# mLSTM gate columns carried in the score products, and rotated q with both halves of two heads on one set of partitions

### What is the reference?

```python
# attention: 8 heads, 128 plain and 64 rotary dimensions
q_pe = apply_rope(q_pe, ...)   # [x1*cos - x2*sin, x1*sin + x2*cos]
k_pe = apply_rope(k_pe, ...)   # one k_pe for all heads
s = einsum('bqhd,bkhd->bhqk', qn, k_nope) + einsum('bqhr,bkr->bhqk', qp, k_pe)
...
# mLSTM: 4 heads of 512, inner width 2048, q, k, v by 4x4 blocks on the diagonal
q = blockdiag_proj(xc, w_q); k = blockdiag_proj(xc, w_k); v = blockdiag_proj(xm, w_v)
qkv = concatenate([q, k, v], -1)
ig = qkv @ w_ig + b_ig
lf = log_sigmoid(qkv @ w_fg + b_fg)
s = einsum('bhid,bhjd->bhij', q, k) * w_intra
```

### What was edited?

In attention the rotated q of a group of four heads is laid out so that one set of 128 partitions holds both halves of two heads: partitions 0 to 63 the first half of the rotary dimensions and 64 to 127 the second, 32 partitions of each for either head. The shared key is spread the same way, in two versions with zeros for the other head. A head's rotary part is then one product per block of queries. The rotation writes this layout with four operations on 64 partitions in place of two on 128.

In the mLSTM the product with the gate columns is left out. GpSimd copies the chunk's 8 gate columns behind each half of the transformed q, so that the score products, 264 and 136 columns wide in place of 256 and 128, also make the gates' contribution. VectorE adds it up once per head, when it takes the scores out of the bank.

```diff
--- before.py
+++ after.py
@@ -203,7 +203,7 @@
             cqT = v(RC, S)
             ckvT = v(RC, S)
             kpe = v(2, S)
-            kpe_of = v(HEADS_PER_ROPE, 2, S)
+            kpe_of = v(2, S)
             rt = v(2, 2, S)
             qpe = v(2, 2, S)
             qn = v(HEADS, S)
@@ -277,6 +277,7 @@
             val = v(TC, IC, V_COLS)
             p = v(M_HEADS, 384)
             gv = v(TC, 2 * M_HEADS)
+            gqk = v(TC, 2 * M_HEADS)
             pre = v(TC, 2 * M_HEADS)
             fa = v(TC, M_HEADS)
             fb = v(TC, M_HEADS)
@@ -299,7 +300,7 @@
             cv2 = v(2, S)
             xc = v(4, S)
             w3 = v(2, P + V_COLS)
-            qk = v(2, S)
+            qk = v(2, 2, P + 2 * M_HEADS)
             conv_end = v.at
 
             v.at = later
@@ -541,8 +542,9 @@
 
             pool.wait_ge(sem("kpe_ready"), 1)
             for j in range(HEADS_PER_ROPE):
+                b, e = divmod(j, 2)
                 rows = slice(j * HALF, (j + 1) * HALF)
-                nc.gpsimd.tensor_copy(A.kpe_of[rows, j], A.kpe[rows]).then_inc(sem("kpe_of_ready"), 1)
+                nc.gpsimd.tensor_copy(A.kpe_of[rows, e], A.kpe[rows, b]).then_inc(sem("kpe_of_ready"), 1)
 
 
 
@@ -621,6 +623,9 @@
                     w_blocks[:, 1:3, c].unsqueeze(2).broadcast_to([P, 2, P // BLK, BLK]), ALU.mult
                     ).then_inc(sem("w3_made"), 1)
                 own.settle()
+                if c >= 2:
+                    pool.wait_ge(sem("scored"), c - 1)
+                nc.gpsimd.tensor_copy(M.qk[:, c % 2, 0, P:], gate_qk[:, c]).then_inc(sem("gate_cols"), 1)
             moe(1)
 
 
@@ -977,6 +982,15 @@
                 own.did(V.tensor_tensor(dst[:, 0], A.rt[:, 0, 0], A.rt[:, 1, 1], ALU.subtract))
                 return V.tensor_tensor(dst[:, 1], A.rt[:, 0, 1], A.rt[:, 1, 0], ALU.add)
 
+            def rotated_pairs(dst):
+
+                for u, rows in enumerate((slice(0, 64), slice(64, P))):
+                    own.did(V.tensor_tensor(dst[0:64, u], A.rt[rows, 0, 0], A.rt[rows, 1, 1], ALU.subtract))
+                    last = V.tensor_tensor(dst[64:P, u], A.rt[rows, 0, 1], A.rt[rows, 1, 0], ALU.add)
+                    if u == 0:
+                        own.did(last)
+                return last
+
             dve.wait_ge(sem("cT_ready"), 2)
             own.did(rotate(bank[6][:, :]))
             own.settle()
@@ -994,7 +1008,7 @@
                     rotate(src).then_inc(sem("proj_by_dve"), 1)
                     dve.wait_ge(sem("proj_by_dve"), n_by_dve)
                     own.settle()
-                    rotated(A.qpe[:, j]).then_inc(sem("rotated"), 1)
+                    rotated_pairs(A.qpe[:, j]).then_inc(sem("rotated"), 1)
                     dve.wait_ge(sem("rotated"), j + 1)
                 elif what == "v":
                     V.tensor_copy(A.val[:, j // 2, (j % 2) * 512:(j % 2) * 512 + 512], src
@@ -1217,18 +1231,25 @@
                     dve.wait_ge(sem("qkv_made"), d + 1)
                     if d >= 2:
                         dve.wait_ge(sem("scored"), d - 1)
-                    V.tensor_copy(M.qk[:, d % 2], bank[2 + d % 2][:, 0:S]).then_inc(sem("qk_ready"), 1)
+                    V.tensor_copy(M.qk[:, d % 2, :, 0:P], bank[2 + d % 2][:, 0:S].rearrange("p (t s) -> p t s", t=TC)
+                                  ).then_inc(sem("qk_ready"), 1)
 
                 if c >= 3 and (c - 3) % CPH == CPH - 1 or c == IC + 1:
                     h = (c - 3) // CPH if c <= IC else M_HEADS - 1
                     dve.wait_ge(sem("scored"), (h + 1) * CPH)
-                    V.tensor_scalar(M.p[:, h], bank[6][:, 0:384], HD ** -0.5, None, ALU.mult
-                                    ).then_inc(sem("s_taken"), 1)
+                    blocks = bank[6][:, 0:3 * V_COLS].rearrange("p (b n) -> p b n", b=3)
+                    if h == 0:
+                        own.did(V.tensor_copy(M.gqk, blocks[:, 0:TC, P:]))
+                    else:
+                        own.settle()
+                        own.did(V.tensor_tensor(M.gqk, M.gqk, blocks[:, 0:TC, P:], ALU.add))
+                    V.tensor_scalar(M.p[:, h].rearrange("p (b n) -> p b n", b=3), blocks[:, :, 0:P], HD ** -0.5, None,
+                                    ALU.mult).then_inc(sem("s_taken"), 1)
 
             dve.wait_ge(sem("v_ready"), IC)
             own.did(V.tensor_reduce(M.gv, M.val[:, :, :, P:].rearrange("p t c n -> p t n c"), AX.X, ALU.add))
             own.settle()
-            own.did(V.tensor_tensor(M.gv, M.gv, bank[7][:, 0:16].rearrange("p (t n) -> p t n", t=TC), ALU.add))
+            own.did(V.tensor_tensor(M.gv, M.gv, M.gqk, ALU.add))
             own.settle()
             own.did(V.tensor_tensor(M.pre, M.gv, gate_b[:, :].unsqueeze(1).broadcast_to([P, TC, 2 * M_HEADS]), ALU.add))
             own.settle()
@@ -1437,9 +1458,8 @@
                     for q, (lo, n) in enumerate(((0, P), (P, S))):
                         dst, qs = bank[i % 2][:, lo:lo + n], slice(q * P, (q + 1) * P)
                         mm(dst, A.qn[:, i, qs], A.kn[:, i, 0:n], start=True, stop=False, skip_group_check=True)
-                        for b in range(2):
-                            mm(dst, A.qpe[:, grp, b, qs], A.kpe_of[:, j, b, 0:n], start=False, stop=False,
-                               skip_group_check=True)
+                        mm(dst, A.qpe[:, grp, j // 2, qs], A.kpe_of[:, j % 2, 0:n], start=False, stop=False,
+                           skip_group_check=True)
                         last = mm(bank[i % 2][:, lo + n - P:lo + n], ident_bf[:, :], causal_bf[:, :], start=False,
                                   stop=True, skip_group_check=True)
                     last.then_inc(sem("s_made"), 1)
@@ -1696,24 +1716,23 @@
                     w3, xc, xm = M.w3[:, c % 2], M.xc[:, c % 4], M.xm[:, c % 4, TAPS - 1:]
                     mm(bank[2 + c % 2][:, 0:S], w3[:, 0:P], xc, start=True, stop=True)
                     for t in range(TC):
-                        mm(bank[7][:, t * 8:t * 8 + 8], xc[:, t * P:(t + 1) * P], gate_qk[:, c],
-                           start=(c == t == 0), stop=False, skip_group_check=True)
-                    for t in range(TC):
                         last = mm(bank[4 + c % 2][:, t * V_COLS:(t + 1) * V_COLS], xm[:, t * P:(t + 1) * P],
                                   w3[:, P:], start=True, stop=True)
                     last.then_inc(sem("qkv_made"), 1)
                 if i >= 3:
                     c = i - 3
                     pe.wait_ge(sem("qk_ready"), c + 1)
-                    q, k = M.qk[:, c % 2], M.xc[:, c % 4]
+                    pe.wait_ge(sem("gate_cols"), c + 1)
+                    q, k = M.qk[:, c % 2].rearrange("p t n -> p (t n)"), M.xc[:, c % 4]
                     h, first = divmod(c, CPH)
                     if h and first == 0:
                         pe.wait_ge(sem("s_taken"), h)
 
 
-                    mm(bank[6][:, 0:S], k[:, 0:P], q, start=(first == 0), stop=False, skip_group_check=True)
-                    mm(bank[6][:, S:S + P], k[:, P:S], q[:, P:S], start=False, stop=False, skip_group_check=True
-                       ).then_inc(sem("scored"), 1)
+                    mm(bank[6][:, 0:V_COLS + P], k[:, 0:P], q[:, 0:V_COLS + P], start=(first == 0), stop=False,
+                       skip_group_check=True)
+                    mm(bank[6][:, V_COLS + P:2 * V_COLS + P], k[:, P:S], q[:, P:V_COLS + P], start=False, stop=False,
+                       skip_group_check=True).then_inc(sem("scored"), 1)
 
 
             def z(c):
```

### What does the profiler show before the change?

One profiled execution on the slowest core, in us unless ns is written; L12 is line 12 of the kernel. 1 busy time (PEld: TensorE's weight loads), 2 busy tenths in 40 slices (PEclk: granted clock), 3 DMA queues, 4 the chain that ended last, 5 costly groups with the idle time before them and its releaser, 6 DMA issues.

```text
span 787.7 us, 10484 instructions
## 1 busy us (share of the span) xinstructions
PE 751.6 (95%) x3980; PEld 443.2 (56%) x3980; DVE 311.5 (40%) x643; ACT 193.2 (25%) x343; POOL 59.1 (8%) x95
## 2 busy tenths in 40 slices
PE   7999999999999999899999999979899999999984
PEld 2768455444344434379999997767544344434431
DVE  1426154211121112168776678876511121112214
ACT  0324121101011101066554665341201011101103
POOL 3130020000000000041221000001100000000000
PEclk9999999999999999999999999999999999999998
DMA  8956453999999999995332433039699999999992
GB/s 332 417 218 260 169 237 154 422 420 421 421 422 421 421 423 421 422 421 209 113 114 79 161 124 145 1 150 393 271 413 421 421 420 421 421 422 421 421 422 101
DMA packets 35593, 245.88 MB, mean 312 GB/s; under 512 B 4321, under 2 KB 5089, under 8 KB 7009
## 3 DMA queue, kind: packets, MB, share of 16 engines
q1 hardware_dynamic: 35552, 245.36, 76.5%
HBM read 244.29 MB, written 1.05 MB: 311 GB/s over the span
## 4 chain that ended last, share of the span: by engine, by line
PE 80%; DMA 8%; DVE 6%; SPq 3%; ACT 2%; issue 1%; DVEq 0%; ACTq 0%
PE bank L1598 23%; PE bank L1629 12%; DMA ring<-in_moe 7%; PE bank L1555 4%; PE bank L1571 4%; PE bank L1427 3%; PE bank L1657 3%; PE bank L1658 3%; PE bank L1659 3%; SPq L441 3%; PE bank L1415 2%; PE bank L1371 2%; PE bank L1797 2%; PE bank L1798 2%; PE bank L1799 2%
## 5 line engine op out<-in xcount | busy, mean ns | idle before, releaser
L1151 DVE TENSOR_TENSOR arena<-arena,bank 128x512 f32<-128x512 f32 x16 | 11.0, 687 | 220.9 <-ACT arena L739 220.9
L1598 PE MATMUL bank<-ring,x_tok 128*64 128x512 f32 x384 | 85.9, 596 | 4.3 <-DMA ring<-in_moe 4.3
L1629 PE MATMUL bank<-ring,arena 128*64 128x512 f32 x384 | 85.0, 595 | 0.0
L1598 PE MATMUL bank<-ring,xT 128*64 128x512 f32 x384 | 84.0, 593 | 0.7 <-issue 0.7
L1659 PE MATMUL bank<-xT_r,w_lo 128*128 128x256 f32 x248 | 69.8, 282 | 0.0
L739 ACT ACTIVATE arena<-bank 128x512 f32<-128x512 f32 x16 | 9.6, 598 | 228.7 <-PE bank L1598 228.7
L1598 PEld LDWEIGHTS bank<-ring,x_tok 128*64 128x64 f32 x384 | 26.4, 137 | 59.8 <-issue 50.2
L1598 PEld LDWEIGHTS bank<-ring,xT 128*64 128x64 f32 x384 | 27.5, 137 | 54.1 <-issue 53.9
L1629 PEld LDWEIGHTS bank<-ring,arena 128*64 128x64 f32 x384 | 26.5, 137 | 49.6 <-issue 48.0
L1657 PE MATMUL bank<-xT_r,w_hi 128*128 128x256 f32 x168 | 49.0, 292 | 0.0
L1658 PE MATMUL bank<-w_hi 128*128 128x256 f32 x168 | 47.5, 283 | 0.0
(11 more groups left out here) (304 smaller groups left out, 1271.5 us busy)
## 6 DMA issues: line engine op xcount, KB each, us to landing
ring<-in_moe SPq DMA_DIRECT2D x144, 1024.0 KB, 17.6
arena<-in_moe SPq DMA_DIRECT2D x48, 1024.0 KB, 20.8
ring<-in_mlstm SPq DMA_DIRECT2D x24, 1024.0 KB, 6.0
ring<-in_mla_o SPq DMA_DIRECT2D x1, 4096.0 KB, 24.7
ln_gb<-in_ln SPq DMA_DIRECT2D x4, 1024.0 KB, 14.2
ring<-in_mla_ukv SPq DMA_DIRECT2D x1, 2048.0 KB, 15.5
ring<-in_mla_in SPq DMA_DIRECT2D x3, 576.0 KB, 7.6
ring<-in_mla_uq SPq DMA_DIRECT2D x1, 1536.0 KB, 11.1
```

The costliest lines, as they stand in the source:

```text
L1598: last = mm(bank[4 + m][side[e], :], xg[:, k, side[e]], w[:, m, e], start=(k == 0), stop=(k == DC - 1), skip_group_check=True)
L1629: last = mm(bank[5 - half][side[e], :], E.hT[:, f, side[e]], w[:, ff, e], start=(f == 0), stop=(f == FC - 1), skip_group_check=True)
```

### How fast was the old version?

| | before |
|---|---|
| median of 3 runs | 790.34 us (790.27 to 790.71) |
| the profiled execution's own time | 789.47 us |
| its span in the profile | 787.7 us |
| TensorE busy | 751.6 us, 95% |
| VectorE busy | 311.5 us, 40% |
| ScalarE busy | 193.2 us, 25% |
| GpSimd busy | 59.1 us, 8% |
| granted TensorE clock, mean | 0.994 |

### Faster or slower?

New time over old: 0.9898, so faster.

| | before | after |
|---|---|---|
| median of 4 runs | 790.53 us (790.27 to 791.65) | 782.10 us (780.43 to 785.34) |
| ratio, 95% interval | | 0.9898 (0.9877 to 0.9918) |
| the profiled execution's own time | 789.47 us | 782.89 us |
| its span | 787.7 us | 780.8 us |
| TensorE busy | 751.6 us | 741.2 us |

What follows compares the result with a forecast made beforehand. TensorE was taken to bound both stretches that the change touches. From 790.3 us, 3.8 us for attention and 4.9 us for the mLSTM were subtracted, giving 781.6 us, between 779.5 and 785.5.

Steps and rivals of the forecast that it cites:

- Attention, forecast 3.8 us: Attention heads: halved rotary products bring a head from about 3.1 to about 2.6 us, 3.8 us over the heads.
- The loop's own period: Attention's softmax loop on VectorE and ScalarE, from reduction to normalisation's end, takes 2.6 us and limits a head.
- the saving per head: Attention: 0.65 us less TensorE work per head, but 0.5 us gained, as the softmax loop then limits.
- The rotation, forecast free: Ahead of attention's heads: the split rotation adds four VectorE operations where VectorE waits for projections anyway, costing nothing.
- The mLSTM, forecast 4.9 us: mLSTM loop: removed gate products give 0.36 us a chunk, 5.8 over 16; wider scores cost 0.4; net 4.9 us.
- the wider scores: mLSTM score products, 8 columns wider in four passes: under 0.03 us a chunk, 0.4 us in all.
- The loop's ends: mLSTM's last chunks, without inner products to hide in, may keep a little of the gain.
- In the steady chunks VectorE kept up: mLSTM chunks: VectorE idles 1.0 us in each waiting for ScalarE, so it follows the shorter TensorE work.
- The expert layers pass the gain on: MoE: transfers are released by TensorE's ring use, so the gain passes whole; if attention's were swallowed, about 785.5 us.
- The clock: Attention: short TensorE waits drop the granted clock until the output projection ends, about 28 us more, near 810; slower 0.02.

Runs made afterwards that it cites:

- the later comparison: The unchanged kernel before, run again beside the one with only the mLSTM part changed: seven runs, one at 789.0 us, six at 791.1 to 792.8 us.

### Why was the prediction right?

The kernel went from 790.5 to 782.1 us, and 781.6 had been forecast, between 779.5 and 785.5. The main cause of the gain is what was named: TensorE, which bounds both stretches, has less to do. Attention gave 3.1 us and the mLSTM's loop 5.2 us. With each part made alone the same stages gave 3.15 and 5.14 us, and left the other stage within 0.02 us. Both terms of the sum were off, attention by 0.7 us one way and the mLSTM by 0.3 us the other, and that 0.3 is what two larger errors left. That the total came within 0.5 us of the forecast is therefore partly luck.

- **Attention, forecast 3.8 us, measured 3.14.** That halving the rotary products would hand the bound from TensorE to the softmax loop was right: with the remaining rotary product left out too, five of seven intervals between the row-maximum reductions were 2.46 or 2.47 us, although TensorE had 0.65 us less to do; the other two fell where the clock was at half speed. The loop's own period was forecast at 2.6 us and is 2.47. Mis-sized was the saving per head, put at 0.5 us for nearly all heads. Most heads took 3.12 us; they now take 2.47 and 2.86 us in turn, 2.66 on average, which is near the forecast 2.6 for another reason than the one given. TensorE works in order, so when VectorE is late with one head's probabilities, the transposes and with them the next scores start late, and the delay comes back one head later. And the interval between the first two heads was latency-bound already, 2.48 us before and 2.47 after. The first scores and every second steady interval gained the full 0.65 us, the steady ones between them 0.26.

- **The rotation, forecast free: right.** Four operations on 64 partitions take 0.42 us each, the same as the two on 128 that they replace. VectorE's idle time before the next projection's result fell from 1.37 to 0.36 us, and the projections' stretch of 17.50 us stayed as it was.

- **The mLSTM, forecast 4.9 us, measured 5.16**, by two errors that nearly cancel. A chunk gave 0.43 us, not 0.33: the products behind the gate products took 0.08 us less once they followed a product of 256 columns, and the wider scores cost 0.02 us instead of 0.03 (4.43 us a chunk against 4.41 with no columns carried). That would be 6.9 us over 16 chunks. The loop's ends kept 1.7 us of it, where 0.5 had been allowed: the second interval between chunks grew from 4.87 to 5.25 us and the last from 3.25 to 3.74, each instead of falling by 0.43. TensorE waits for VectorE there, and these waits grew from 1.0 to 2.4 us. What sets VectorE's pace in these two intervals was not followed further. In the steady chunks VectorE kept up, as forecast: its wait for ScalarE fell from about 1.0 to about 0.56 us in three chunks of four. With the gate products left out and nothing in their place, these waits were 2.4 us as well and the loop's stretch was 5.46 us shorter; so the waits come from the removal itself, and carrying the columns costs 0.3 us.

- **The expert layers pass the gain on: right.** The first took 210.92 us before, 210.99 after and 210.73 with the attention part alone, although it ends on a transfer. That transfer started 169.3 us after the layer's first expert product both before and after, and in this layer the queue that issues the transfers waited 51 us in 38 waits for one line of TensorE's products, so the transfers moved with TensorE.

- **The clock: named as the strongest way to a slower kernel, at 2 in 100, and not met in attention.** The granted clock was 1.00 through attention's heads in the profiled run of after, behind a wait of 1.12 us. But in the one run with the rotary product left out altogether it did fall there, to 0.50, behind a wait of 1.78 us; the reductions then stood 3.96 and 2.71 us apart instead of 2.47, 1.7 us lost. So such a fall does occur in this stage. In that run the clock came back after some 7 us and not at the stage's end, so the forecast price of 28 us was far too high for it.

The profiled pair shows 6.9 us between the spans and not 8.3. Of the other 1.4 us, 0.5 is a later start of the projections, 0.2 lies in the expert layers, and 0.7 in the mLSTM's way out, where the clock fell in both kernels behind a wait of 4.4 us. The half-speed products, 0.43 us apart instead of 0.23, lasted until about 525.2 before, 3.1 us after the restart at 522.04, and until about 518.8 after, 4.5 us after the restart at 514.30. So TensorE ran 1.4 us longer at half speed, which costs half of that, the 0.7. This happened in the profiled runs; that it differs between other runs is seen only in their mean clocks.

### What carries over to other kernels?

A small product in a chain of float32 products costs more than its columns: four records of 8 columns took 0.36 us and slowed those behind them, while the same columns at the end of existing products took 0.02 us a chunk. When work is taken from the bound engine, look first for the loop that will bind next, over two iterations if the engine works in order, and look at the loop's first and last iterations apart from the rest: 16 chunks at 0.43 us became 5.2 us. Judge a change of one per cent by the lengths of the stages that it touches. Attention and the loop agreed within 0.03 us between the kernels that had the same code in them, while whole runs of one kernel spread over 5 us; where the clock falls, a stage of the same code differed by up to 1.9 us.

### What did the runs show of the hardware?

**The clock also fell behind products that use few rows, with no idle time.** In the run with the attention part alone the granted clock went to 0.60 and 0.55 from 452 to 456 us. TensorE had not been idle; it had just done these, from 449.63 on, with weights and moving data on 4 partitions:

```profile
449.63 1.99 PE L1754 MATMUL bank<-arena,head_row 4*128 4x256 f32 x8
451.46 0.50 PE L1756 MATMUL bank<-ident,arena 4*128 4x4 f32 x4
```

The products behind them came 0.21 us apart instead of 0.12, and the stretch took some 1.5 us more. In the run with the gate products left out the clock fell behind the same products, to 0.51 and 0.64. The other profiled runs, of before and of after among them, have the same products and kept 1.00 there, so it doesn't happen each time, and no run shows what makes the difference. The times of some kernels order by their mean clock: after, 780.4 and 781.3 us at 0.994, 782.9 at 0.992 and 785.3 at 0.990; before, in the later comparison, 789.0 at 0.994 and 791.1 to 792.8 at 0.990. But with the gate products left out the four runs took 783.4 to 786.9 us, all at 0.992, so the clock is not the whole of the spread.

**VectorE and GpSimd delay each other, and moving one moves the loss.** Before, GpSimd's copy and product fell on VectorE's chain of three operations:

```profile
377.48 1.91 DVE L1207 SCALAR_TENSOR_TENSOR arena<-arena,cols 128x256 f32<-128x256 f32 x3
378.07 0.47 POOL L617 COPY arena<-gate_v 128x8 f32<-128x8 f32 x1 [3.83 <-PE bank L1702]
378.50 0.61 POOL L618 TENSOR_TENSOR arena<-block_mask,w_blocks 128x256 f32<-128x256 f32 x1
379.31 1.21 DVE L1189 TENSOR_TENSOR w_lo<-ring,w_hi 128x1024 fp32r<-128x1024 f32 x1
```

After, GpSimd starts when the scores are done, and its work falls on the pass over the weights instead:

```profile
369.49 1.53 DVE L1221 SCALAR_TENSOR_TENSOR arena<-arena,cols 128x256 f32<-128x256 f32 x3
370.64 0.86 POOL L620 TENSOR_TENSOR arena<-block_mask,w_blocks 128x256 f32<-128x256 f32 x1
370.94 1.64 DVE L1203 TENSOR_TENSOR w_lo<-ring,w_hi_tail 128x1024 fp32r<-128x1024 f32 x1
```

The chain fell from 1.91 to 1.53 us and the pass rose from 1.21 to 1.64: 3.12 us became 3.17. In the same run of after, the chain at 357.32 and the pass at 358.76, with nothing on GpSimd beside them, took 1.52 and 1.22 us. The Trainium skill, SBUF — State Buffer, section SBUF: two separate sides, says that a VectorE operation with two inputs in SBUF and a GpSimd operation that reads SBUF take turns at a shared pair of ports, the later one waiting for the earlier to end. The rows agree in the main: the pass started at 370.94, GpSimd's product ended at 371.50, and 371.50 + 1.21 = 372.71 is close to the pass's end at 372.58.
